# TensorE sums all eight chunks of squares of the first norm, and GpSimd adds none of them

**Profiler page.** The page is one execution under the profiler, slowest core; times in us unless marked ns, Lnnn a source line. Parts: engine busy times, 40 slices in busy tenths (PEclk is TensorE's granted clock), DMA queues, the critical chain, the costliest instruction groups (busy, mean ns, idle before and its releaser), DMA issues.

```text
span 1633.6 us, 30942 instructions
## 1 busy us (share of the span) xinstructions
PE 1542.5 (94%) x11438; PEld 1363.7 (83%) x11438; DVE 1131.8 (69%) x1901; ACT 797.8 (49%) x1437; POOL 123.2 (8%) x139
## 2 busy tenths in 40 slices
PE   5899998899899999999899999999999889999998
PEld 3688887888688888878786799999898669999997
DVE  5986866544798888887635478875675765577654
ACT  3545554243545445322455567765445445666532
POOL 2000052512000000010000010001000001000000
PEclk9999999999899999999899999999899999999999
DMA  9355510002345445566431045566454214255552
GB/s 367 111 177 178 184 55 1 3 2 78 105 166 180 166 158 177 183 209 223 162 108 52 10 147 193 183 195 212 144 167 135 86 64 142 90 186 189 182 190 90
DMA packets 62956, 230.78 MB, mean 141 GB/s; under 512 B 6800, under 2 KB 8080, under 8 KB 62352
## 3 DMA queue, kind: packets, MB, share of 16 engines
q1 hardware_dynamic: 61408, 223.37, 40.7%
q0 software_dynamic: 1168, 5.80, 1.1%
q10 hardware_dynamic: 288, 0.33, 0.1%
HBM read 228.43 MB, written 1.05 MB: 140 GB/s over the span
## 4 chain that ended last, share of the span: by engine, by line
PE 85%; DVE 8%; ACT 4%; issue 2%; POOL 1%; DMA 1%; ACTq 0%; DVEq 0%; POOLq 0%
PE proj L653 23%; PE proj L655 23%; PE proj L654 22%; PE bank L705 1%; DVE w_low L2155 1%; PE bank L912 1%; ACT w_high L1637 1%; PE bank L932 1%; PE bank L929 1%; DMA ident_sb<-ident 1%; PE proj L1134 1%; DVE h_low L2188 1%; DVE tmp L2199 1%; POOL tmp L1504 1%; PE proj L1135 1%
## 5 line engine op out<-in xcount | busy, mean ns | idle before, releaser
L653 PE MATMUL proj<-h_high,w_high 128*128 128x256 f32 (+1 forms) x1776 | 583.6, 329 | 20.0 <-DVE h_low L2188 13.7
L655 PE MATMUL proj<-h_high,w_low 128*128 128x256 f32 (+1 forms) x1776 | 571.5, 322 | 0.0
L654 PE MATMUL proj<-h_low,w_high 128*128 128x256 f32 (+1 forms) x1776 | 569.8, 321 | 0.0
L2155 DVE TENSOR_TENSOR w_low<-w_raw,w_high 128x1024 fp32r<-128x1024 f32 x322 | 393.2, 1224 | 152.9 <-ACT w_high L1637 151.7
L1637 ACT ACTIVATE w_high<-w_raw 128x1024 fp32r<-128x1024 f32 x322 | 337.9, 1054 | 231.1 <-PE proj L655 226.0
L653 PEld LDWEIGHTS proj<-h_high,w_high 128*128 128x128 f32 x1776 | 337.3, 190 | 55.5 <-issue 18.9
L655 PEld LDWEIGHTS proj<-h_high,w_low 128*128 128x128 f32 x1776 | 337.8, 190 | 27.5
L654 PEld LDWEIGHTS proj<-h_low,w_high 128*128 128x128 f32 x1776 | 337.4, 190 | 25.5
L653 PE MATMUL proj<-act_high,w_high 128*128 128x256 f32 (+1 forms) x608 | 190.5, 313 | 0.1
L655 PE MATMUL proj<-act_high,w_low 128*128 128x256 f32 (+1 forms) x608 | 189.7, 312 | 0.0
L654 PE MATMUL proj<-act_low,w_high 128*128 128x256 f32 (+1 forms) x608 | 189.4, 311 | 0.0
(11 more groups left out here) (411 smaller groups left out, 1882.9 us busy)
## 6 DMA issues: line engine op xcount, KB each, us to landing
w_raw<-w_stream SPq DMA_DIRECT2D x322, 512.0 KB, 3.4
a_ring<-a_stream SPq DMA_DIRECT2D x80, 512.0 KB, 4.1
a_first<-a_head SPq DMA_DIRECT2D x4, 1024.0 KB, 17.9
a_first<-a_stream SPq DMA_DIRECT2D x4, 1024.0 KB, 18.5
x<-x_in SPq DMA_DIRECT2D x1, 2048.0 KB, 10.3
late_tab<-late_tables POOLq DMA_DIRECT2D x1, 1408.0 KB, 6.6
cond_rows<-cond_rows SPq DMA_DIRECT2D x1, 1024.0 KB, 5.6
cond_rows<-cond_rows POOLq DMA_DIRECT2D x1, 1024.0 KB, 5.1
```

Source lines behind the costliest of these rows:

```text
L653: mm(out_, wh, xh, start=first, stop=False)
L654: mm(out_, wh, xl, start=False, stop=False)
L655: return mm(out_, wl, xh, start=False, stop=last)
L2155: v.tensor_tensor(wl(n), RAW[:, n % 4, :], wh(n), ALU.subtract).then_inc(w_low, 1)
```

**Starting point.**

| what | us |
|---|---|
| median of three runs | 1641.49 |
| the runs | 1639.89 to 1641.80 |
| the profiled execution | 1635.43 |
| its span | 1633.6 |
| TensorE busy | 1542.5 (94%) |
| VectorE busy | 1131.8 (69%) |
| ScalarE busy | 797.8 (49%) |
| GpSimd busy | 123.2 (8%) |

**Task.**

```python
def rms_norm(x, g):
    y = xf * lax.rsqrt(jnp.mean(xf * xf, axis=-1, keepdims=True) + EPS)
    return (y * g.astype(jnp.float32)).astype(x.dtype)

def modulate(h, shift, scale):
    return h * (1 + scale) + shift

def ada_mod(cond, w, b):
    m = (jax.nn.silu(cond) @ w + b)[..., None, :]
    return jnp.split(m, 6, axis=-1)
...
h_lat = modulate(rms_norm(lat, norm1_g[i]), sh1, sc1)
h_ctx = modulate(rms_norm(cx, norm1_g[i]), csh1, csc1)
y_ctx, y_lat = ab_mixer(h_ctx, h_lat, ab_w_in[j], ...)   # begins with h @ w_in
```

**Change tried.** The first norm is no longer in the list of norms whose chunks GpSimd adds up, so that TensorE sums all eight chunks; GpSimd's call goes. In TensorE's second group of modulation matmuls, the spread of the factor is issued ahead of the wait for the last transfer of modulation columns, no longer behind it.

```diff
-SUMMED = ("n1_0", "n2_0", "n1_1", "n2_1", "mix", "final1", "cross", "mlp", "final2")
+SUMMED = ("n2_0", "n1_1", "n2_1", "mix", "final1", "cross", "mlp", "final2")
...
             for g in range(2):
                 for k in range(KC):
+                    if g == 1 and k == 4:
+                        norm_spread("n1_0")
                     if k % 4 == 0:
                         pe.wait_ge(a_first[2 * g + k // 4], 16)
-                    if g == 1 and k == 4:
-                        norm_spread("n1_0")
                     last = mm(MROWS[g][:], CW[:, k, :], A16[:, 4 * g + k // 2, k % 2 * 512:(k % 2 + 1) * 512], start=(k == 0), stop=(k == KC - 1))
...
-            sum_early("n1_0")
             pool.wait_ge(mod_ready, 1)
             pool.dma_start(GTAB[:], gdn_tables).then_inc(gdn_in, 16)
```

**Predicted.** It took the kernel to wait for VectorE from 14 to 43 us, with the end of TensorE's sums deciding after the change: 32.3 us, 1.7 us later. It forecast 1642.9 us, between 1639.8 and 1646.0.

**Effect.** Run time stayed within half a per cent, up by 0.15%.

The changed kernel took 1642.43 us, the median of 21 runs, against 1640.91 us for the kernel before in the same rounds. The medians lie 1.5 us apart; the ratio of the two kernels over the rounds is 1.0015, with a 95% interval of 1.0009 to 1.0021, which stands for about 2.5 us slower. One execution of each kernel (3252.76 us before, 1761.33 us after) lies far above all its others and does not enter the ratio. The other 20 of the changed kernel lie in three groups: six from 1639.98 to 1640.86 us, six from 1642.13 to 1642.62, eight from 1644.26 to 1645.33. The profiled execution is one of the last group.

What follows compares the result with a forecast made beforehand.

Steps and rivals of the forecast that it cites:

- The lead of VectorE turns into a wait: VectorE's first norm: five slowed products end about 5 us earlier, but the reciprocal behind the eighth must wait for TensorE's sums.
- What the front waited for before: From 14 to 43 us the kernel was said to wait for VectorE: sixteen products, reciprocal, subtraction, first norm's scaling.
- The pace of the sums: TensorE's first-norm sums: some 0.11 us per matmul at 2.4 GHz and 0.22 at 1.2 GHz.
- The end of the sums at 32.3 us: TensorE's 64 matmuls begin at 23.0 us, 44 done before the clock falls at 27.9, 20 after: 1.7 us later.
- The spread saves nothing: TensorE's second modulation group: the moved spread gains nothing, having already run before the last four matmuls without visible column wait.
- The step on the moment of the fall: During TensorE's first-norm sums: the granted clock falls at 27.9 us as before, taken as likelier than full clock throughout.

**Why the prediction was right, and where a step of it missed.**

**The cause.** TensorE's sums of the first norm grew from 24 to 64 matmuls of one column, and in the course of them the granted clock falls from 1.00 to 0.50 of 2.4 GHz. In the profiled execution they took 11.48 us instead of 4.08 and ended at 35.4 us instead of 30.6, though they began 2.6 us earlier. The root, VectorE's reciprocal with the eight products behind it, and TensorE's second group of modulation matmuls all stand behind them; the first projection came 4.84 us later in the trace. With the sums moved to TensorE and the spread left where it was, the ratio was 1.0011 (1.0000 to 1.0021); with the spread moved alone, 1.0001 (0.9992 to 1.0010). With only two of the five chunks moved, the sums ended before the clock fell in the profiled execution, and the kernel was faster than before (0.9986, 0.9977 to 0.9996). With all five moved and the reciprocal behind VectorE's last product instead of the eighth, the ratio was 1.0000 (0.9991 to 1.0010), and in its trace the first projection came 1.5 us earlier than in that of the changed kernel: so the products that stand behind the wait seem to be part of the loss.

**The lead of VectorE turns into a wait: held.** The prediction said that without GpSimd's adds the slowed products would end about 5 us earlier and that this would be spent waiting for the root. A product beside the adds took 2.27 us, and takes 1.22 without them; the eighth ended at 26.8 us instead of 31.0, 4.2 us earlier, and the reciprocal then waited 9.42 us, where it had waited 0.39. The Trainium skill's page "GPSIMD Engine Reference", in section 8, Key points, says that GpSimd shares its SBUF interfaces with VectorE and gets in the way of VectorE instructions with two SBUF inputs. The trace agrees: these products read two tiles in SBUF, and they take nearly twice as long while GpSimd adds.

**What the front waited for before: read too simply.** The prediction said that the kernel waits there for VectorE. In the old trace the chain that ended last runs through GpSimd's adds and TensorE's sums as far as the root, and only then through VectorE's products:

```profile
24.39 2.07 POOL tmp L1504
26.51 4.09 PE bank L705 x24
30.62 0.73 ACT std L1661 x4
```

With a wait of 0.39 us at the reciprocal the two sides were nearly even, so this did not harm the forecast.

**The pace of the sums: held.** Some 0.11 us per matmul at the full clock and 0.22 at half were worked out from the old rows. In the changed kernel 22 of the 64 begin in the 2.4 us before the clock falls, 0.11 us each, and 42 in the 9.0 us after it, 0.21 us each. With seven wide matmuls put between the chunks, which kept the clock at 1.00, all 64 came at 0.11 us. That also shows what the move could have given at best: 64 matmuls at full clock are an estimated 7.1 us, which from 23.9 us ends at 31.0 us, and from the 23.1 us at which they began in the kernel with the sums moved alone at 30.2 us, against 30.6 us before.

**The end of the sums at 32.3 us: the term that was mis-sized.** The prediction let the sums begin at 23.0 us and the clock fall at 27.9 us, the moments of the one old trace, and so came to a delay of 1.7 us. In the profiled execution of the changed kernel the first group ended only at 24.1 us, because six of its 16 matmul records began before their pace rose from one in 0.85 us to one in 0.43 us, where four had done so before, and the clock fell at 26.3 us: the sums ended at 35.4 us, 4.8 us later than before, almost three times the forecast. In the kernel with the sums moved alone, which differs only in the place of the spread, the first group ended at 23.3 us, the clock fell at 28.1 us and the sums ended at 32.2 us: a delay of 1.6 us. So 1.7 us happens, and 4.8 us happens as well. Both traces are of timed executions: the delay of 4.8 us belongs to one of 1644.40 us and that of 1.6 us to one of 1642.45 us. The changed kernel's runs lie in three groups, near 1640.4, 1642.4 and 1644.8 us, so the two traces fit the upper two; the lowest, which is no slower than before, has no trace, and that its sums met a later fall of the clock is not shown.

The Trainium skill's page "TensorE: Matmul & The Clock Gate", in Part 1, What's actually happening, says that the activity window of the clock gate runs freely and does not start anew with the kernel, so that the number of slow matmuls differs from run to run. The traces here agree: six slow records in the first group of the changed kernel and four in that of the kernel with the sums moved alone, and 26.3 and 28.1 us for the fall, under the same instructions up to there.

**The spread saves nothing: held,** by the ratio of 1.0001 (0.9992 to 1.0010) of the kernel in which the spread alone was moved.

**The time.** 1642.9 us was forecast, between 1639.8 and 1646.0, with no change beyond 0.2% as the likeliest; 1642.43 us was measured, 0.15% slower. The forecast lies 1.4 us above the median of three runs that was known, a little less than the 1.7 us of its own sum. That the median came so close is partly luck: it lies in the middle one of three groups 2 us apart, with six runs below that group and eight above. The step on the moment of the fall was too sure.

**What to carry to other kernels.**

When work moves from a slow engine to a fast one, price it at the clock that the fast engine will have under that work: here 42 of 64 matmuls of one column ran at 1.2 GHz, 9.0 of their 11.5 us, although TensorE was not idle ahead of the fall. Look also for the point at which the move stops paying. With two of GpSimd's five chunks moved, the sums just fitted in front of the fall of the clock in the profiled execution (27.4 against 27.9 us), and the kernel took 1638.44 us (ratio 0.9986); with all five moved it took 1642.43 us (1.0015). An engine that gets faster ahead of a wait gains only what the wait's other side allows: VectorE was 4.2 us earlier at the reciprocal, and waited 9.42 us there. And look at how the runs are spread before you explain a median by one trace: here two profiled executions with the same 64 matmuls differ by 3.2 us in the end of the sums.

**What the runs showed of the hardware that was not expected.**

- The granted clock fell from 1.00 to 0.50 during back-to-back matmuls of one column, with TensorE busy in every row of the stretch, at 26.3 us in one execution and at 28.1 us in another. With seven matmuls of 512 columns among the same 64, it stayed at 1.00 for 13.1 us.
- Records of the wide matmuls ahead of the sums came 0.85 us apart, the pace that others have at a granted clock of 0.50, until 18.9 us in one execution and 16.9 us in another, while the granted clock was printed as 1.00.
- A float32 matmul of 512 columns shows as two of 0.43 us at the full clock, so that with an added one a chunk took 1.75 us instead of about 0.9.
- One profiled execution of a kernel can lie several microseconds from its median for reasons that are not the change's: from the first projection to the end it took 1587.2 us in the one of before and 1590.6 to 1592.8 us in all the others.
